# A decoder layer on eight cores: the pair results of each norm's squares are added once more on VectorE, and the ones-matmuls of the norm's sum go from four to two

## The chip, the cores and the metric

The kernel runs on the 8 cores of one Trainium2 chip. Each core runs the same program on its own part of the batch (one prompt sequence of 2048 tokens, and 16 of the 128 short sample sequences). The metric is the device time in microseconds of the slowest core.

## The reference, cut to what matters

One layer of a hybrid decoder is computed for a prompt group and a sample group with the same weights. Every sub-layer stands behind an RMS norm over the 1024 channels of a token:

```python
def rmsnorm(x, g):
    xf = x.astype(jnp.float32)
    var = jnp.mean(xf * xf, axis=-1, keepdims=True)
    return (xf * lax.rsqrt(var + EPS) * g.astype(jnp.float32)).astype(x.dtype)

def layer_forward(x, ...):
    x = x + 0.5 * swiglu(rmsnorm(x, ffn1_norm), ...)              # F1
    h = rmsnorm(x, mix_norm)                                      # M
    u_lru, gate, u_pool = split(h @ w_in)
    ...                                                           # conv, RG-LRU scan, pooling
    x = x + concat([y_lru, y_pool]) @ w_out
    x = x + cross_attend(rmsnorm(x, xattn_norm), mem_k, mem_v)    # X
    x = x + 0.5 * swiglu(rmsnorm(x, ffn2_norm), ...)              # F2
    return x
# final: rmsnorm(x, final_norm)                                   # Z
```

The widths are: d_model 1024, feed-forward 2816, 4 attention heads over 256 memory tokens.

## The kernel before

**Layout.** Activations lie transposed: channels on the 128 partitions in eight tiles (c = 0 to 7), tokens along the free axis. A core's 2048 prompt tokens are four blocks A0, A1, B0, B1 of 512 tokens, and its 128 sample tokens are block S. A norm is named by its kind and its block: F1A0 is the first feed-forward norm of block A0, MB0 the mixer norm of B0, ZS the final norm of S. There are five kinds (F1, M, X, F2, Z) and five blocks, so 25 norms.

**One norm.** `squares` writes the squares of the eight channel tiles as bf16, each on ScalarE (`square_a`, L536) or VectorE (`square_v`, L766), into a buffer `sq`: hM, yM or, for S, hS. Outside the three norms in `WHOLE` (F1A0, ZB1, ZS), `pair` (L774) then adds tiles 2 and 3 to tiles 0 and 1, and 6 and 7 to 4 and 5, one VectorE instruction for each half. `norm_sum` multiplies what is left (tiles 0, 1, 4, 5) with a 128 x 128 matrix of 1/1024, `onesm`, and accumulates in one PSUM bank: this adds over the partitions and over the tiles and gives the mean in every partition. In the profile these matmuls stand under the line of the helper `group` (L309) with `onesm` as input. ScalarE makes the scale from it, Ln (L543) and Exp (L545), and `norm_apply` (L784) on VectorE multiplies x, gain and scale into hM, hF, hS or, at the end, back into xT, two tiles at a time. Each two tiles signal on their own, and the first matmul group that reads a norm's result waits for them one after another.

**The work around it.** The feed-forward parts run as ("f1", A), ("f1", B), ("f2", A), ("f2", B); A covers blocks A0, A1 and, in f1, S; B covers B0, B1 and, in f2, S. Each is cut into thirds of the 22 hidden tiles: gate and up projections (groups of 8 matmuls, hF by weight slab), ScalarE's tanh (L530), VectorE's products (L743, L751), then the down projection (groups of 7 or 8 matmuls over a) and its addition to x on VectorE (L759). Beside it, as side work, go the mixer and the attention of each block, one block after the other, A0 then A1 beside ("f1", B), B0 then B1 beside ("f2", A), and the sample's chain. Their projections on TensorE are L309 and L429 (w_out), their additions to x L967 and L1014. Weights come as slabs of 128 x 2048 by GpSimd's DMA queue (L1030) into eight shared buffers.

**The order.** No engine chooses at run time. A planner (`Conductor.choose`) runs the whole program once with modelled times for every instruction. Every task is a generator that yields what it needs next: an engine, events, PSUM banks, a buffer, a slab, and a rank. For the engine that can start first, it takes the lowest rank among the tasks that are ready within a slack of 0.15 us (TensorE) or 0.05 us (others) of that start. The order that results is written out for all five queues, and each engine takes its queue in order and waits at semaphores. Feed-forward matmuls have the rank 5 and so fill what the side work (rank 1 or 2) leaves. The slabs' loads are placed by the same planner.

Of the kernel before, what the change touches and what calls it, by code (L numbers as in the profile page):

```python
# [9 lines left out]
ALU = mybir.AluOpType  # L10
# [5 lines left out]
WIDTH = {"A0": 512, "A1": 512, "B0": 512, "B1": 512, "S": 128}  # L16
# [8 lines left out]
WHOLE = ("F1A0", "ZB1", "ZS")  # L25
SLAB = 2048

PE, ACT, DVE, POOL, SP = "PE", "ACT", "DVE", "POOL", "SP"
# [140 lines left out]
class Program:  # L169
# [34 lines left out]
    def norm_sum(self, nid, b, sq, slot, squared): pass  # L204
# [45 lines left out]
    def down_x(self, F, t, d, b, slot): pass  # L250
    def square_v(self, nid, b, c, sq, keys): pass
    def pair(self, nid, b, sq, half, keys): pass
    def norm_apply(self, nid, gi, b, dst, rs, part, fr): pass
    def mem_apply(self): pass
    def mem_kst(self, c, slot): pass
# [36 lines left out]
class TensorProgram(Program):  # L292
# [42 lines left out]
    def norm_sum(self, nid, b, sq, slot, squared):  # L335
        C, W = self.C, WIDTH[b]
        for k in squared:
            self.pe.wait_ge(*self.ev(*k))
        ps = self.room(slot)
        tiles = range(8) if nid in WHOLE else (0, 1, 4, 5)  # L340
        self.group(ps[:, 0:W], [(C.onesm[:], sq[:, c, 0:W]) for c in tiles]).then_inc(*self.filled(slot, "sum", nid))

    def mem_sum(self, slot):
# [361 lines left out]
class VectorProgram(Program):  # L705
# [62 lines left out]
    def pair(self, nid, b, sq, half, keys):  # L768

        C, e, W = self.C, self.dve, WIDTH[b]  # L770
        for k in keys:
            e.wait_ge(*self.ev(*k))
        lo = 4 * half
        e.tensor_tensor(sq[:, lo:lo + 2, 0:W], sq[:, lo:lo + 2, 0:W], sq[:, lo + 2:lo + 4, 0:W], ALU.add).then_inc(*self.up("pair", "pair", nid, half))  # L774

    def norm_apply(self, nid, gi, b, dst, rs, part, fr):
        C, e, W = self.C, self.dve, WIDTH[b]
# [441 lines left out]
def need(eng, *keys, banks=None, slab=False, hold=(), rank=None):  # L1219
    return Need(eng, keys, banks, slab, hold, rank)  # L1220
# [154 lines left out]
def walk(E, C, K):  # L1375
# [117 lines left out]
    def summed(nid, b, sq, kind="side"):  # L1493
        if nid in WHOLE:
            squared = [at_last[nid, x] for x in (ACT, DVE) if (nid, x) in at_last]
        else:
            squared = [("pair", nid, 0), ("pair", nid, 1)]
        g = yield need(PE, *squared, banks=(kind, 1))
        slot = g.slots[0]
        E.norm_sum(nid, b, sq, slot, squared)  # L1500
        g = yield need(ACT, ("sum", nid), hold=[rs[b]])
        lo, hi = RCOL[b]
        E.norm_rstd(nid, C.rstd[:, lo:hi], hi - lo, slot, g.fr)
# [132 lines left out]
    def block(b, F, rank):  # L1636

        nid = "M" + b
        yield from squares(nid, b, C.hM8, xs(F, 2, b), hM)
        yield from summed(nid, b, C.hM8)  # L1640
        yield from products(nid, 1, b, lambda c: C.hM8[:, c, :], [("sum", nid)])
        rfr = None
# [32 lines left out]
        nid = "X" + b  # L1675
        yield from squares(nid, b, C.hM8, xs("mx", b), hM)
        yield from summed(nid, b, C.hM8)
        yield from products(nid, 2, b, lambda c: C.hM8[:, c, :], [("sum", nid)])
        for d in range(8):
# [29 lines left out]
        nid = nid_of("f2", b)  # L1709
        yield from squares(nid, b, C.hM8, xs("xa", b), hM)  # L1710
        yield from summed(nid, b, C.hM8)
        hM.give(0, ("sum", nid))
        yield from products(nid, 4, b, to_hF(b), hF_free(("f2", b[0]), b))
# [400 lines left out]
```

## Time and profile before

| | |
|---|---|
| median of 3 runs | 1414.6 us (1413.16 to 1415.77) |
| profiled execution, its own device time | 1414.7 us |
| its span, first to last instruction, on the slowest core (core 4) | 1413.0 us |
| spans of the eight cores | 1400.6 to 1413.0 us |
| TensorE busy | 1339.6 us, 95% |
| VectorE busy | 845.9 us, 60% |
| ScalarE busy | 499.6 us, 35% |
| mean granted TensorE clock, core 4 | 0.988 |

The profile is one execution, seen on core 4. Busy time is the time in which at least one instruction of the engine ran. Matmuls overlap each other in the engine's pipeline, so the mean duration of one is longer than the distance from one to the next. PE is TensorE's matmuls, PEld its weight loads, DVE VectorE, ACT ScalarE, POOL GpSimd. Names in a row are tensors of the program: output, arrow, inputs.

### The profile page before, as it was taken

How to read it: one execution, taken by the hardware profiler on the slowest of the kernel's cores; microseconds unless marked ns; L12 is line 12 of the kernel's file. 1: busy time of each engine (PE TensorE's matmuls, PEld its weight loads, DVE VectorE, ACT ScalarE, POOL GpSimd, SP SyncE). 2: the span in 40 equal slices, each digit the busy share in tenths (PEclk: the TensorE clock that was granted, in tenths of full speed). 3: DMA queues.
4: the chain of work that ended last, by engine and by line, in shares of the span. 5: the costliest groups of instructions: out<-in, count | busy, mean ns of one | idle time of the engine just before them, and what ended most of it. 6: DMA issues, size and time to landing. Idle time of an engine off the chain costs nothing.

```text
span 1413.0 us, 23739 instructions; the slowest of 8 cores (1400.6 to 1413.0 us)
## 1 busy us (share of the span) xinstructions
PE 1339.6 (95%) x7522; PEld 663.2 (47%) x7668; DVE 845.9 (60%) x1578; ACT 499.6 (35%) x940; POOL 143.3 (10%) x303
## 2 busy tenths in 40 slices
PE   3979999998999999999999999999999999999996
PEld 1545555543444444454444444444454455555553
DVE  4624454487856668556778657488555774444446
ACT  3411141125534246244537344065353351010123
POOL 1011000000010010101011111111111110000000
PEclk9999999999999999999999999999999999999998
DMA  9489734308565464664577787897979886344403
GB/s 216 94 168 217 133 61 75 56 18 144 90 105 91 74 121 83 105 105 83 106 137 126 129 148 136 143 168 110 171 136 156 139 176 149 61 68 70 68 6 135
DMA packets 44328, 161.62 MB, mean 114 GB/s; under 512 B 5296, under 2 KB 7344, under 8 KB 42672
## 3 DMA queue, kind: packets, MB, share of 16 engines
q0 software_dynamic: 38448, 137.77, 57.9%
q1 hardware_dynamic: 5760, 22.30, 4.7%
q8 instruction: 68, 1.11, 0.3%
q14 instruction: 52, 0.43, 0.1%
HBM read 286.14 MB, written 11.67 MB: 211 GB/s over the span
## 4 chain that ended last, share of the span: by engine, by line
PE 86%; DMA 8%; issue 2%; DVE 2%; ACT 0%; SPq 0%; POOL 0%; DVEq 0%; ACTq 0%; POOLq 0%
PE psb L309 82%; PE psb L429 4%; DMA slab<-wout 2%; DMA slab<-wo 1%; DMA slab<-win 1%; DMA slab<-wk 1%; DMA slab<-wq 1%; DMA xT<-x 1%; DMA slab<-cv 1%; PE psb L461 1%; DVE xT L784 1%; DVE hF L784 0%; DVE hM L784 0%; PE psb L495 0%; DVE R L828 0%
## 5 line engine op out<-in xcount | busy, mean ns | idle before, releaser
L309 PE MATMUL psb<-hF,slab 128*128 128x512 bf16 (+1 forms) x3434 | 659.6, 347 | 9.2 <-DVE hF L784 4.5
L309 PEld LDWEIGHTS psb<-hF,slab 128*128 128x128 bf16 x3520 | 313.6, 98 | 333.0 <-issue 13.2
L309 PE MATMUL psb<-a,slab 128*128 128x512 bf16 (+1 forms) x1725 | 327.1, 346 | 2.2 <-issue 0.3
L530 ACT ACTIVATE sgt<-psb 128x512 f32<-128x512 f32 (+1 forms) x220 | 116.8, 533 | 482.3 <-PE psb L309 471.4
L743 DVE SCALAR_TENSOR_TENSOR sgt<-sgt,psb 128x512 f32<-128x512 f32 (+1 forms) x220 | 132.6, 606 | 185.0 <-ACT sgt L530 184.6
L309 PEld LDWEIGHTS psb<-a,slab 128*128 128x128 bf16 x1760 | 157.2, 98 | 163.5 <-issue 1.0
L759 DVE SCALAR_TENSOR_TENSOR xT<-psb,xT 128x512 f32<-128x512 f32 (+1 forms) x240 | 143.3, 608 | 114.9 <-PE psb L309 112.2
L751 DVE TENSOR_TENSOR a<-sgt,psb 128x512 bf16<-128x512 f32 (+1 forms) x220 | 132.2, 606 | 57.7 <-PE psb L309 43.2
L309 PE MATMUL psb<-hM,slab 128*128 128x512 bf16 x626 | 144.1, 384 | 7.4 <-DVE hM L784 3.4
L309 PEld LDWEIGHTS psb<-hM,slab 128*128 128x128 bf16 x640 | 62.1, 98 | 84.9 <-issue 14.1
L536 ACT ACTIVATE hM<-xT 128x512 bf16<-128x512 f32 (+1 forms) x118 | 67.3, 603 | 87.4 <-DVE xT L967 39.8
L429 PE MATMUL psb<-yM,slab 128*128 128x512 bf16 x252 | 58.1, 386 | 4.9 <-DMA slab<-wout 4.5
L309 PE MATMUL psb<-yM,slab 128*128 128x512 bf16 x254 | 56.5, 379 | 3.3 <-DMA slab<-wo 2.5
L784 DVE SCALAR_TENSOR_TENSOR hF<-xT,gains_s,rstd 128x512 bf16<-128x512 f32 (+1 forms) x80 | 48.8, 664 | 5.1 <-ACT rstd L545 5.1
L784 DVE SCALAR_TENSOR_TENSOR hM<-xT,gains_s,rstd 128x512 bf16<-128x512 f32 x64 | 44.1, 744 | 5.1 <-ACT rstd L545 5.1
L1030 POOL DMA_DIRECT2D slab<-f2gu x44 | 23.2, 528 | 230.2 <-PE psb L309 222.3
L967 DVE TENSOR_TENSOR xT<-xT,psb 128x512 f32<-128x512 f32 (+1 forms) x40 | 24.1, 606 | 35.1 <-PE psb L429 35.1
L1030 POOL DMA_DIRECT2D slab<-f1gu x44 | 23.5, 536 | 207.0 <-PE psb L309 182.7
L1014 DVE TENSOR_TENSOR xT<-xT,psb 128x512 f32<-128x512 f32 (+1 forms) x40 | 24.1, 606 | 31.1 <-PE psb L309 31.0
L429 PEld LDWEIGHTS psb<-yM,slab 128*128 128x128 bf16 x256 | 25.2, 100 | 36.4 <-issue 8.1
L692 ACT ACTIVATE R<-psb,nmx 128x256 f32<-128x256 f32 x64 | 29.4, 481 | 32.4 <-DVE nmx L975 30.7
L309 PEld LDWEIGHTS psb<-yM,slab 128*128 128x128 bf16 x256 | 24.7, 98 | 34.0 <-issue 5.2
(160 smaller groups left out, 957.3 us busy)
## 6 DMA issues: line engine op xcount, KB each, us to landing
slab<-f1gu POOLq DMA_DIRECT2D x44, 512.0 KB, 6.3
slab<-f2gu POOLq DMA_DIRECT2D x44, 512.0 KB, 6.8
slab<-win POOLq DMA_DIRECT2D x30, 512.0 KB, 7.5
slab<-wout POOLq DMA_DIRECT2D x20, 512.0 KB, 6.6
slab<-wq POOLq DMA_DIRECT2D x20, 512.0 KB, 6.5
slab<-wo POOLq DMA_DIRECT2D x20, 512.0 KB, 6.5
slab<-ck POOLq DMA_DIRECT2D x16, 512.0 KB, 9.0
slab<-cv POOLq DMA_DIRECT2D x16, 512.0 KB, 10.2
```

The lines of the kernel that those rows point to most:

```text
L309: ins = self.pe.matmul(out, l, r, start=(i == 0), stop=(i == len(pairs) - 1))
L429: ins = self.pe.matmul(ps[:, 0:W], v[:, k, (d % 2) * 128:(d % 2) * 128 + 128], y[:, k, 0:W], start=(i == 0), stop=(i == 7))
L530: e.activation(C.sgt[i][:, 0:W], C.psb[slot[0]][:, 0:W], AF.Tanh, scale=0.5).then_inc(*self.up("tanh", "t", F, t, fl, b))
L536: e.activation(sq[:, c, 0:W], C.X[b][:, c, :], AF.Square).then_inc(*self.up("sqa", "sq", nid, c))
L692: ins = e.activation(C.P[k][:, i * 256:(i + 1) * 256], C.psb[slots[i // 2][0]][:, (i % 2) * 256:(i % 2) * 256 + 256], AF.Exp, bias=C.nmx[k ...
L743: e.scalar_tensor_tensor(s, s, 1.0, C.psb[slot[0]][:, 0:W], ALU.add, ALU.mult).then_inc(*self.taken(slot, "s", F, t, fl, b))
L751: e.tensor_tensor(C.a[:, fl, f0:f0 + W], C.sgt[i][:, 0:W], C.psb[slot[0]][:, 0:W], ALU.mult).then_inc(*self.taken(slot, "a", F, t, fl, b))
L759: e.scalar_tensor_tensor(x, C.psb[slot[0]][:, 0:W], 0.25, x, ALU.mult, ALU.add).then_inc(*self.taken(slot, "x", F, t, b, d))
L784: ins = e.scalar_tensor_tensor(x if dst is None else dst(c), x, C.gains[:, gi, c:c + 1], rs, ALU.mult, ALU.mult)
L967: e.tensor_tensor(x, x, C.psb[slot[0]][:, 0:W], ALU.add).then_inc(*self.taken(slot, "x", "mx", b, d))
L1014: e.tensor_tensor(x, x, C.psb[slot[0]][:, 0:W], ALU.add).then_inc(*self.taken(slot, "x", "xa", b, d))
L1030: self.pool.dma_start(out=self.C.slabs[i][:, 0:n], in_=src[:, 0:n]).then_inc(*self.dma("w%d" % i, "slab", key))
```

## The change

A new VectorE instruction, `four`, adds tiles 4 and 5 (the second half's pair result) to tiles 0 and 1 (the first half's), behind both pairs. `norm_sum` then takes tiles 0 and 1 only, two matmuls instead of four, and waits for `four` instead of the two pairs. This holds for the 22 norms outside `WHOLE`. The new instruction is a step of its own for the planner, on VectorE, so that the order of all queues is planned anew.

```diff
+    def four(self, nid, b, sq): pass
...
-        tiles = range(8) if nid in WHOLE else (0, 1, 4, 5)
+        tiles = range(8) if nid in WHOLE else (0, 1)
         self.group(ps[:, 0:W], [(C.onesm[:], sq[:, c, 0:W]) for c in tiles]).then_inc(*self.filled(slot, "sum", nid))
...
+    def four(self, nid, b, sq):
+
+        C, e, W = self.C, self.dve, WIDTH[b]
+        for half in range(2):
+            e.wait_ge(*self.ev("pair", nid, half))
+        e.tensor_tensor(sq[:, 0:2, 0:W], sq[:, 0:2, 0:W], sq[:, 4:6, 0:W], ALU.add).then_inc(*self.up("pair", "four", nid))
...
         if nid in WHOLE:
             squared = [at_last[nid, x] for x in (ACT, DVE) if (nid, x) in at_last]
         else:
-            squared = [("pair", nid, 0), ("pair", nid, 1)]
+            yield need(DVE, ("pair", nid, 0), ("pair", nid, 1))
+            E.four(nid, b, sq)
+            squared = [("four", nid)]
         g = yield need(PE, *squared, banks=(kind, 1))
```

## Rows read from the trace of the kernel before

**Rows 1.** The page: engines' busy time; chain that ended last, by engine.

```profile
PE 1339.6 (95%) x7522; PEld 663.2 (47%) x7668; DVE 845.9 (60%) x1578; ACT 499.6 (35%) x940; POOL 143.3 (10%) x303
...
PE 86%; DMA 8%; issue 2%; DVE 2%; ACT 0%; SPq 0%; POOL 0%; DVEq 0%; ACTq 0%; POOLq 0%
```

**Rows 2.** Stages: window, length, busy us of each engine, clock, DMA share, GB/s.

```profile
300.00:350.00 50.00, 44.66 (x233) 20.69 (x235) 36.29 (x76) 19.47 (x31) 5.27 (x10) 0.93 0.60 98
700.00:750.00 50.00, 49.54 (x267) 23.82 (x271) 40.66 (x72) 16.65 (x24) 6.33 (x12) 1.00 0.68 128
800.00:850.00 50.00, 44.20 (x256) 22.39 (x260) 23.36 (x49) 20.90 (x47) 6.86 (x13) 0.97 0.84 143
1100.00:1150.00 50.00, 48.50 (x291) 24.12 (x295) 39.87 (x72) 23.16 (x34) 6.33 (x12) 1.00 0.87 147
```

**Rows 3.** TensorE's waits: for whom, us in total, times, longest us.

```profile
PE psb L309 <- ACT hM L536: 19.3, 2, 17.9
...
PE psb L309 <- DVE hF L784: 4.5, 4, 3.2
...
PE psb L309 <- DVE hM L784: 3.4, 4, 2.1
```

**Rows 4.** The pair's line: count, duration ns min/median/max, first and last start, form.

```profile
L774 DVE TENSOR_TENSOR hM<-hM x30: 672/681/693, 197.5 to 1384.5; 128x1024 bf16<-128x1024 bf16 x30
L774 DVE TENSOR_TENSOR hS<-hS x8: 283/284/294, 31.6 to 1144.9; 128x256 bf16<-128x256 bf16 x8
L774 DVE TENSOR_TENSOR yM<-yM x6: 680/684/692, 30.4 to 1135.2; 128x1024 bf16<-128x1024 bf16 x6
```

**Rows 5.** Timeline around ZB0's sum: start us, us, engine, line, instruction [idle before].

```profile
1384.47 0.68 DVE L774 TENSOR_TENSOR hM<-hM 128x1024 bf16<-128x1024 bf16 x1
...
1386.55 1.03 PE L309 MATMUL psb<-hM,onesm 128*128 128x512 bf16 x4
1386.89 0.69 DVE L759 SCALAR_TENSOR_TENSOR xT<-psb,xT 128x512 f32<-128x512 f32 x1 [0.82 <-PE psb L309]
...
1387.41 10.06 PE L309 MATMUL psb<-a,slab 128*128 128x512 bf16 x77
```

**Rows 6.** Timeline around the narrow sum of F1S.

```profile
34.92 0.39 PE L309 MATMUL psb<-hS,onesm 128*128 128x128 bf16 x4
...
35.14 15.09 PE L309 MATMUL psb<-hF,slab 128*128 128x512 bf16 x79
```

**Rows 7.** Timeline around MA0's sum and the first use of its products.

```profile
310.07 0.68 DVE L774 TENSOR_TENSOR hM<-hM 128x1024 bf16<-128x1024 bf16 x1
...
312.15 1.03 PE L309 MATMUL psb<-hM,onesm 128*128 128x512 bf16 x4
...
318.45 0.50 PE L309 MATMUL psb<-hM,slab 128*128 128x512 bf16 x1 [2.15 <-DVE hM L784]
```

**Rows 8.** Timeline around MB0's sum.

```profile
714.30 0.68 DVE L774 TENSOR_TENSOR hM<-hM 128x1024 bf16<-128x1024 bf16 x1
...
715.23 1.02 PE L309 MATMUL psb<-hM,onesm 128*128 128x512 bf16 x4
```

**Rows 9.** Timeline of the last microseconds: VectorE's last run of products.

```profile
1400.55 8.81 DVE L784 SCALAR_TENSOR_TENSOR xT<-xT,gains_s,rstd 128x512 f32<-128x512 f32 x18
```

**Rows 10.** Timeline: the first pair from 800 us on, XS's.

```profile
800.00 0.28 DVE L774 TENSOR_TENSOR hS<-hS 128x256 bf16<-128x256 bf16 x1
```

**Rows 11.** Timeline behind a wait for a slab of wout.

```profile
806.17 0.59 PE L429 MATMUL psb<-yM,slab 128*128 128x512 bf16 x2 [2.73 <-DMA slab<-wout]
...
806.95 7.98 PE L429 MATMUL psb<-yM,slab 128*128 128x512 bf16 x29 [0.18 <-issue]
```

**Rows 12.** Timeline behind a wait for a slab of wk.

```profile
91.78 3.57 PE L309 MATMUL psb<-R,slab 128*128 128x256 bf16 x16 [6.38 <-DMA slab<-wk]
...
97.65 1.91 PE L309 MATMUL psb<-R,slab 128*128 128x256 bf16 x16
```

## The prediction

> **What bounds the kernel now.** I read the page first, for who is busy and who ended last. TensorE is busy 1339.6 of 1413.0 us and holds 86% of the chain that ended last; VectorE is busy 845.9 us, 60%; DMA waits hold 8% of the chain [rows 1]. So time taken from TensorE should show almost in full, and time given to VectorE only where VectorE is late. Then the stages. From 700 to 750 us TensorE is busy 49.54 of 50 us although VectorE stands at 40.66. From 800 to 850 it is busy only 44.20 us with VectorE at 23.36 and the DMA engines at 0.84, and from 300 to 350 44.66 us; in these two the granted clock dips to 0.97 and 0.93 [rows 2]. TensorE's own waits say for what, apart from weight slabs: the results of norms, 4.5 us for hF and 3.4 us for hM. The 17.9 us within the row of 19.3 are the wait for the first x, ahead of a norm that the change leaves alone [rows 3].
>
> **How many norms.** There are 25: F1, M, X and F2 for five blocks and Z for five. Three (F1A0, ZB1, ZS) add their squares whole and stay as they are. Of the other 22, 18 are 512 tokens wide and 4 (F1S, MS, XS, F2S) are 128 wide. The pair instructions confirm it: 30 + 6 wide and 8 narrow, two for each norm [rows 4].
>
> **What is removed.** Two of four ones-matmuls in each of the 22. A matmul's listed duration overlaps its neighbours', so the price has to be read from distances between starts. Behind the sum of ZB0 the next group starts 1387.41 - 1386.55 = 0.86 us later: 0.215 us for each of the four, 0.43 us for the two removed [rows 5]. In a narrow norm four take 35.14 - 34.92 = 0.22 us, two 0.11 [rows 6]. Gross: 18 x 0.43 + 4 x 0.11 = 7.74 + 0.44 = **8.2 us** of TensorE. The Trainium skill ("TensorE: Matmul & The Clock Gate", Back-to-back issue gap) has two figures for a 512-column matmul: some 131 ns sustained behind weight loads, and about 216 ns by a formula for the isolated gap. By the first, the gross gain would be an estimated 36 x 0.131 = 4.7 us plus the narrow ones; the trace agrees with the second.
>
> **What is added.** One VectorE add for each norm, of 128 x 1024 bf16 in place, the very form of the pair, so its duration is not an unknown: 0.68 us wide, 0.28 us narrow [rows 4]. 18 x 0.68 + 4 x 0.28 = 13.4 us, which brings VectorE from 845.9 to 859 us, 61%. It costs nothing where TensorE has other groups queued. If that cover were gone, each wide norm would lose 0.68 us plus a semaphore step and win 0.43 us.
>
> **What waits for it.** The order of every engine is fixed ahead by a planner with modelled times, and TensorE takes its queue in order: a sum placed too early blocks every matmul behind it. So I looked at how long a sum starts after its last pair ends. For ZB0 it is 1386.55 - 1385.15 = 1.40 us [rows 5]; for MA0 312.15 - 310.75 = 1.40 us [rows 7]; for MB0 only 715.23 - 714.98 = 0.25 us [rows 8]. The last I take as the bare step from VectorE to TensorE. By the same reading 17 of the 22 sums start 0.95 us or more after their pair, because the planner let a running group of matmuls end. An add of 0.68 us fits into 1.40 - 0.25 = 1.15 us; at 0.95 it misses by hundredths. At the five tight places (like MB0) the sum can go behind one more group of eight matmuls, which fills TensorE. Behind the new add on VectorE's queue stand evictions of the feed-forward parts, and TensorE waits for their banks. VectorE idles 0.82 us ahead of the eviction at 1386.89 [rows 5], more than the add is long, so the banks come free in time.
>
> **The two places where a norm is exposed.** (a) MA0, at 312 us: the first feed-forward part has ended and TensorE has only narrow down matmuls left before it waits 2.15 us for the products of this norm [rows 7]. The last pair ends at 310.75; an add right behind it ends at 311.43, and the sum can keep its place. Behind one eviction (0.69 us) and the gap ahead of it, it ends near 312.4, so up to 0.5 us late, against 0.43 us that the shorter sum gives back. Bounds here: 0 and 0.5 us off the gross count; I take 0.1, since 1.15 us are free. (b) The end. VectorE writes the last 18 products from 1400.55 us on, 8.81 us in one piece [rows 9]: eight are ZB1's, eight ZS's, and so two still belong to ZB0. If ZB0's scale comes later, more of its products slip into this tail. Bounds: 0 us, as ZB0's add has idle time to fall into, and 1.4 us, two more products slipped (2 x 0.70). I take 0.3, near the lower end, because this sum too has 1.15 us free.
>
> **What the transfers keep.** From 800 to 1150 us TensorE leaves some 15 us idle of 350 (seven windows of 50, from 44.20 busy in the first to 48.50 in the last [rows 2]), mostly for slabs. The pairs in it, from 800.00 us on [rows 10], are those of seven wide and two narrow norms: 7 x 0.43 + 2 x 0.11 = 3.2 us saved. Where a slab is asked for when TensorE frees its buffer, the load moves along and the gain stays; where the DMA engines are full, the gain becomes a longer wait. Bounds: 0 and 3.2 us lost. DMA shares of 0.84 and 0.87 there speak for neither end, so I take about half, 1.5 us.
>
> **Sum.** -8.2 + 0.1 + 0.3 + 1.5 = **-6.3 us**. The profiled execution took 1414.7 us around its span of 1413.0, and the median is 1414.6, so the forecast is 1414.6 - 6.3 = **1408.3 us**. With the bounds of the losses (0 to 0.5 + 1.4 + 3.2 = 5.1) this case reaches from 1406.4 to 1411.5.
>
> **The rivals.** The new add makes the planner write another order everywhere, and most of the other results come from this. *One new slab wait.* At 806.17 us TensorE waits 2.73 us for wout; from there 31 matmuls take until 806.95 + 7.98 = 814.93, 8.76 us, where 31 x 0.215 = 6.7 would do: 2.1 us of slow clock, 4.8 us in all [rows 11]. One such wait more leaves -6.3 + 4.8 = -1.5, 1413.1 us. Chance 0.12. *One old wait goes*, as this one may when its slab is asked for a little earlier: -6.3 - 4.8 = -11.1, 1403.5 us. Nothing in the profile prefers either of the two; as waits already stand in the most crowded places, I give this one 0.15. *The side work as the bound.* Blocks A0 to B1 run one after another beside the feed-forward, and 17 of the 22 norms lie between 308 and 1147 us. Were this chain what ends the stretch, matmuls saved in it would buy nothing, and the 4 wide and 1 narrow outside would give 4 x 0.43 + 0.11 = 1.8 us: 1412.8 us. Against it stands that TensorE has work in nearly all of this stretch (49.54 of 50 us busy [rows 2]). Chance 0.10. *Slower.* A slab comes late as wk does near 85 us: 6.38 us of wait, and then 16 matmuls of 256 and 8 of 512 columns take 97.65 - 91.78 = 5.87 us, where 16 x 0.108 + 8 x 0.215 = 3.5 would do at the full clock: 8.8 us in all [rows 12]. If the new order of slab loads on GpSimd's queue gives one such wait in the crowded stretch, where the transfers keep the 3.2 us as well, the change is -8.2 + 0.4 + 3.2 + 8.8 = +4.2, 1418.8 us. It decides from 4.6 us of new wait and slow clock on. Chance 0.08. The rest, 0.55, is the forecast. That a wait costs twice is the granted clock's doing: right after the idle 6.38 us the 16 narrow matmuls take 3.57 us, the next 16 of their kind 1.91 [rows 12], the lower and the upper of its two levels. The Trainium skill (same page, The HAM clock gate) says that an idle array is throttled to 1.2 of 2.4 GHz; the trace agrees. That the change doesn't do what it says I don't count as a case: the matmuls do go.
>
> **How the numbers follow.** About 0.2% (2.8 us) is what a measurement of this kernel can tell from no change. Faster is nearly all of the 0.55, the 0.15, and a small part of the two weak gains: 0.72. Within 0.2%: most of 0.12 and 0.10: 0.19. Slower: 0.09. Eight in ten lie from 1402.5 (through the case of the wait that goes) to 1413.5 us (through the weak gains); the slower case is left out.
>
> **What would show it.** On TensorE 44 matmuls fewer (36 wide, 8 narrow), and every changed sum followed by its next group after 0.43 us. On VectorE 22 more adds of 0.68 and 0.28 us, and its busy time near 859 us. From the last add to the sum 0.25 us or more, with no idle time on TensorE that ends with such an add. TensorE's waits for slabs from 800 to 1150 us should grow by under 3.2 us in total. The prediction is wrong if a new wait of over 2 us stands on TensorE with slow matmuls behind it, if one of the old ones is gone, or if TensorE is less busy by 8 us and the span no shorter.

## The result: 2.0% slower

The changed kernel takes 1443.0 us (median of 5 runs, 1440.96 to 1447.07). Run by turns with it, the kernel before took 1415.8 us (median of 5 runs). The ratio is 1.0200, 95% interval 1.018 to 1.0219. Some executions of any kernel here fall in a slower state of the chip (one of those five took 1562.9 us), and all ratios in this document are of fast runs alone. The forecast was 1408.3 us, with a range that ended at 1413.5 us, and slower had been given a chance of 0.09. The result lies some 29 us above the top of the range.

The page of the changed kernel, busy time of the engines, TensorE and its granted clock in 40 slices of 36 us, and the chain that ended last [rows 1]:

```profile
span 1442.2 us, 23703 instructions; the slowest of 8 cores (1427.5 to 1442.2 us)
...
PE 1342.2 (93%) x7481; PEld 666.0 (46%) x7624; DVE 861.5 (60%) x1602; ACT 501.0 (35%) x941; POOL 143.4 (10%) x303
...
PE   3879999999999999999999999999999858999996
...
PEclk9999999999999999999999999999999968999998
...
PE 83%; DMA 11%; issue 2%; DVE 2%; ACT 1%; POOL 0%; SPq 0%; DVEq 0%; ACTq 0%; POOLq 0%
```

The matmuls are gone: the weight loads, one for each matmul, fell from 7668 to 7624, by 44. VectorE stands at 861.5 us, where 859 was forecast. But DMA's share of the chain rose from 8% to 11%, and three slices of TensorE from 1118 us on read 8, 5 and 8, with the clock at 6 and 8 in the last two. The stages (columns as in [rows 2]) show the same place:

```profile
300.00:350.00 50.00, 44.40 (x232) 20.56 (x233) 36.97 (x75) 18.36 (x29) 4.75 (x9) 0.93 0.53 85
700.00:750.00 50.00, 46.83 (x243) 22.39 (x246) 37.37 (x68) 19.77 (x35) 5.27 (x10) 1.00 0.56 99
800.00:850.00 50.00, 49.69 (x235) 22.80 (x238) 32.44 (x59) 12.04 (x25) 5.27 (x10) 1.00 0.66 116
1100.00:1150.00 50.00, 45.64 (x257) 21.23 (x264) 40.20 (x67) 18.53 (x27) 5.81 (x11) 1.00 0.72 129
1137.00:1196.00 59.00, 35.91 (x257) 20.25 (x259) 26.10 (x55) 11.18 (x27) 6.32 (x12) 0.74 1.01 203
```

From 1137 to 1196 us TensorE is busy 35.91 of 59 us, so it idles 23 us, at a clock of 0.74; the kernel before was busy 57.40 us of the same stretch, at 1.00. The wait of 2.7 us for wout at 806 us [rows 11] is gone, and 800 to 850 is now full (49.69). But TensorE now waits 3.35 us for a slab of wout at 750.44 us, and 700 to 750 fell from 49.54 to 46.83. So the old wait went, as that rival had it, and another came in its place; both are far outweighed by what happens at 1140.

What TensorE does there is the end of the sample's attention, piece by piece. Its timeline (columns as in [rows 5]):

```profile
1141.93 0.62 PE L482 MATMUL psb<-slab,qS 128*32 128x256 bf16 x16 [2.17 <-DMA slab<-ck]
...
1153.83 0.62 PE L482 MATMUL psb<-slab,qS 128*32 128x256 bf16 x16 [2.54 <-DMA slab<-ck]
...
1167.38 0.62 PE L496 MATMUL psb<-slab,RS 128*32 128x256 bf16 x16 [2.06 <-ACT RS L703]
...
1171.29 1.05 PE L496 MATMUL psb<-slab,RS 128*32 128x256 bf16 x16 [3.28 <-DMA slab<-cv]
...
1186.37 1.86 PE L310 MATMUL psb<-oS,slab 128*128 128x128 bf16 x16 [2.38 <-DMA slab<-wo]
...
1190.08 0.37 PE L310 MATMUL psb<-hS,onesm 128*128 128x128 bf16 x2 [1.84 <-DVE hS L782]
1193.59 0.37 PE L310 MATMUL psb<-hF,slab 128*128 128x128 bf16 x2 [3.14 <-DVE hF L792]
...
1195.17 20.21 PE L310 MATMUL psb<-hF,slab 128*128 128x128 bf16 x136 [0.16 <-DVE hF L792]
```

Read it as a chain that runs alone: scores, values, w_o, the sum of F2S, F2S's products, and only then feed-forward matmuls again, with narrow ones first. The sample is a part of ("f2", B), and a weight slab of ("f2", B) comes free only when B0, B1 and S have all used it; four are loaded ahead. Once B0 and B1 have run through those, TensorE has nothing but the sample's chain. What each idle piece ends with matters too: of the 23 us, 14.4 end with the landing of one of the chain's own slabs (wo 6.4, ck 4.7, cv 3.3), and only the rest with results of ScalarE and VectorE. The DMA share is 1.01 in this stretch, where it was 0.78 in the kernel before, and the code loads the sample's slabs only two ahead. The first two slabs of wo are asked for at 1168.56 and 1169.08 us, and TensorE starts on them at 1175.85 and 1178.94. Group 4 of the chain's scores started at 1071.58 us in the kernel before and starts at 1141.93 here.

### The profile page after: what moved, and what is told of

Read it like the earlier page. It is cut to its first block, busy times and chain, and to the rows that moved or that the text cites. A ratio compares the mean times of both kernels' runs of the same rounds, so it can differ in the third digit from the quotient of the medians.

```text
span 1442.2 us, 23703 instructions; the slowest of 8 cores (1427.5 to 1442.2 us)
## 1 busy us (share of the span) xinstructions
PE 1342.2 (93%) x7481; PEld 666.0 (46%) x7624; DVE 861.5 (60%) x1602; ACT 501.0 (35%) x941; POOL 143.4 (10%) x303
## 4 chain that ended last, share of the span: by engine, by line
PE 83%; DMA 11%; issue 2%; DVE 2%; ACT 1%; POOL 0%; SPq 0%; DVEq 0%; ACTq 0%; POOLq 0%
PE psb L310 79%; PE psb L430 4%; DMA slab<-win 2%; DMA slab<-wo 2%; DMA slab<-wout 2%; DMA slab<-cv 2%; DMA slab<-ck 1%; DMA slab<-wk 1%; DMA xT<-x 1%; DVE hF L792 1%; PE psb L462 1%; DVE xT L792 1%; DMA R<-mem 0%; DMA slab<-wq 0%; DVE hM L792 0%
## 5 line engine op out<-in xcount | busy, mean ns | idle before, releaser
L310 PE MATMUL psb<-hF,slab 128*128 128x512 bf16 (+1 forms) x3442 | 667.2, 350 | 12.7 <-DVE hF L792 8.1
```

Of the source, the lines that this page charges most:

```text
L310: ins = self.pe.matmul(out, l, r, start=(i == 0), stop=(i == len(pairs) - 1))
```

## Following the delay back to its first microsecond

Starts of the sample's steps on TensorE, before and after, each the first row of that step: w_out 735.14 and 750.44; sum of XS 803.06 and 826.86; scores of group 1 857.28 and 891.12, of group 2 912.36 and 998.13, of group 3 999.09 and 1075.09. So the chain is 15 us late at 735, 34 us at group 1, 86 us at group 2, and still 76 us at group 3. The jump of 52 us has one place. The kernel before, between the transposes of group 1's output and group 2's scores:

```profile
910.10 0.61 PE L504 MATMUL psb<-ident_b,RS 128*128 128x128 bf16 x8
...
910.97 0.28 DVE L1008 COPY oS<-psb 128x256 bf16<-128x256 bf16 x1
912.36 0.62 PE L481 MATMUL psb<-slab,qS 128*32 128x256 bf16 x16
```

The same three steps in the changed kernel:

```profile
945.36 0.61 PE L505 MATMUL psb<-ident_b,RS 128*128 128x128 bf16 x8
...
991.65 0.28 DVE L1016 COPY oS<-psb 128x256 bf16<-128x256 bf16 x1
...
998.13 0.62 PE L482 MATMUL psb<-slab,qS 128*32 128x256 bf16 x16
```

A copy of 0.28 us waits 45 us. It is the only one of the four that does: from the start of their transposes on, the others start 1.1 to 1.6 us later. Its inputs are there at 946 us; what stands ahead of it on VectorE's queue is block B1's work (convolution, scans, gating) and the feed-forward's evictions. In the code the evictions have rank 0, the block 1 and the sample 2, so at this place the copy comes last. B1's scans on VectorE start at 965.74 us in the kernel before and at 966.21 here: this work did not move. At 911 us the copy was ahead of it, and 34 us later it falls into it.

## The experiments

Each kernel ran by turns with the kernel before on the same chip. Ratios are to that kernel, with 95% intervals; 0.1% is 1.4 us. The line numbers in the experiments' rows are some lines higher than those of the changed kernel.

| run | order of the queues | instructions | ratio | interval |
|---|---|---|---|---|
| 1 | before's | change's | 0.9982 | 0.9967 to 0.9997 |
| 2 | after's | before's | 1.0257 | 1.0242 to 1.0271 |
| 3 | before's | two matmuls, no add | 0.9979 | 0.9967 to 0.9990 |
| 4 | before's | add and four matmuls | 1.0021 | 1.0008 to 1.0033 |
| 5 | new | change's in all norms but XS | 1.0049 | 1.0036 to 1.0063 |
| 6 | new, sample's chain at rank 1 | change's | 0.9982 | 0.9966 to 0.9998 |
| 7 | new, sample's chain at rank 1 | before's | 0.9968 | 0.9957 to 0.9979 |
| 8 | new, slack 0.1 for 0.15 | before's | 1.0060 | 1.0041 to 1.0079 |
| 9 | new, add inside the pair's step | change's | 0.9968 | 0.9958 to 0.9977 |
| 10 | new, sample's chain at rank 1 | change's but F1A1, F1S | 0.9943 | 0.9929 to 0.9958 |
| 11 | new | change's but F1A1, F1S | 1.0163 | 1.0146 to 1.0180 |
| 12 | new, sample's copies at rank 0 | change's | 1.0054 | 1.0035 to 1.0073 |

### Order or instructions (runs 1 to 4)

The planner walks the program with the cost of one version, and the queues are then written with the instructions of the other. `Planned` is what the planner counts, `Program` what the engines get; the values are those of run 1. Run 2 has them the other way round, run 3 has ADD False and TWO True in `Program`, run 4 True and False:

```diff
+class Planned(Estimate):
+    ADD, TWO = False, False
...
 class Program:
+    ADD, TWO = True, True
```

Run 1, the change's instructions in before's order, the add right behind the second pair:

> The change's instructions (22 adds, 44 matmuls fewer) put into the order of the kernel before: each add stands right behind its second pair, every other queue is as it was. Theory A (the loss is the new order: the sample's chain comes a quarter of its attention later and TensorE runs dry at the switch to the last feed-forward part): about 1408 us, between 1405 and 1415, and no dry stretch near 1150 us. Theory B (the loss is the add's latency: 22 norms each stall TensorE by something over 1 us wherever they stand): 1435 us or more, with TensorE waiting for the new add.

Run 2, the instructions of the kernel before in the changed kernel's order:

> The work of the kernel before (no adds, four matmuls in each sum) in the order of the changed kernel. Theory A: as slow as the changed kernel or some us slower, 1440 to 1452 us, with TensorE dry from about 1150 to 1195 us. Theory B: near the kernel before, 1410 to 1420 us, as the adds are gone.

Run 3, before's order and two matmuls without the add. Tiles 4 and 5 of the pair results, half the squares, are left out of the mean:

> Order of before, two matmuls instead of four in 22 sums, and no add: half of the squares is left out of each of these sums, so the outputs are not the reference's. It measures the removal alone. By the prediction's gross price -8.2 us less what the transfers keep: 1406 to 1409 us in both theories; less gain, 1411 or more, would say that waits for slabs take the saved time. Against the run with the adds in the same order it gives the price of the adds: 0 to 1 us by the prediction, over 20 by theory B.

Run 4, before's order, the add, and four matmuls as before; tiles 4 and 5 are counted twice in the mean:

> Order of before, the 22 adds run and all four matmuls kept: tiles 4 and 5 are then counted twice, so the outputs are not the reference's. It measures the add alone. The waits seen on TensorE for the add when half of the matmuls are gone were 3.7 to 4.4 us on every core, so I expect 2 to 5 us more than before (1.0015 to 1.0035). By the prediction, under which the add is covered nearly everywhere: 0 to 1 us.

Run 2 settles the question: the old work in the new order is 2.6% slower, the new work in the old order 0.2% faster. In the new order the change's instructions, adds included, are worth 1.0257 - 1.0200 = 0.57%, 8.1 us, with an interval of some 3.4 us to either side; the gross count was 8.2. In the old order they are worth 2.6 us (run 1), and without the add 3.0 us (run 3), where run 3 had been expected to gain 6 to 9. Where the rest may go can be read from TensorE's waits, in one profile of each kernel. For slabs, averaged over the eight cores, they are 18.0 us in the kernel before, 23.1 in run 3 and 21.4 in run 1. So -8.2 + 5.1 = -3.1 for run 3, measured -3.0. In run 1 TensorE waits in addition for the add, 3.7 to 4.4 us on each core; -8.2 + 3.4 + 3.9 = -0.9, measured -2.6 with an interval of 2.1 us to either side. Run 4 shows the add's price without the matmuls' gain: +3.0 us (interval 1.1 to 4.7), with 3.55 us of such waits. Run 1 against run 3 gives 0.4 us for the same adds, but with 2.7 us to either side. Both fit a price of 1 to 3 us in this order, and the runs do not say it closer. Two rows of TensorE's waits in run 1 (columns as in [rows 3]):

```profile
PE psb L316 <- DMA slab<-win: 5.8, 4, 2.8
...
PE psb L316 <- DVE hM L791: 3.0, 4, 0.8
```

L791 is the add. An order that was written without it leaves it no room at four of the norms in hM on this core, at up to 0.8 us each.

### Which delay (runs 5 to 8)

Run 5 leaves the first late norm of the sample's attention as it was, with four matmuls, and plans anew:

```diff
+    return nid != 'XS'
```

> The change as it was, planned anew, in 21 norms instead of 22: XS, the narrow norm before the sample's attention, stays as it was. Its two small matmuls and one 0.28 us add are worth under 0.5 us. Theory A: the planner writes another order, the sample's chain need not slip, so the time may move by 10 us or more from the changed kernel's, to 1405 to 1425 us. Theory B: 1/22 of the loss goes, about 1442 us.

One narrow norm of 22 moves the time by 1.5%, 21 us, though its own work is 0.11 us of TensorE. F2S's sum stands at 1170.60 us against 1190.08. The traces of run 5 and of the changed kernel show the same instructions in the same order up to 817 us, where XS is summed in run 5.

Runs 6 and 7 give the sample's chain the rank of the blocks:

```diff
-    K.begin(sample(), (2,))
+    K.begin(sample(), (1,))
```

> The changed kernel with one number of the planner changed: the sample's chain gets rank 1, that of the blocks' side work, instead of 2, so that it isn't put off behind them. No instruction is added or removed. Theory A (TensorE ran dry because the sample's chain came late): the dry stretch before the last feed-forward part goes, F2S's sum stands before 1120 us, and the time falls from 1.02 of before to 0.990 to 0.998 of it. Theory B (something in the change other than the order costs the time): still 1.01 or more.

> The kernel before with the same number changed (rank 1 for the sample's chain), as the partner of the run above. Theory A: the kernel before was not dry at the switch, so little changes, 0.995 to 1.003 of before; and the run above lies under this one by the price of the instructions, 3 to 8 us. Theory B: the run above lies over this one.

With the chain at rank 1, F2S's sum stands at 1137.41 us with the change (it was expected before 1120) and at 1107.53 without, and the loss of 2% is gone. But run 6 was to lie 3 to 8 us under run 7, and it lies 0.14% over it, 2 us, with some 2.7 us to either side: in these two orders the change gains nothing. The next section has a reason. Run 8 leaves all work and all ranks and alters only the planner's tie rule for TensorE:

```diff
-        slack = 0.15 if eng == PE else 0.05
+        slack = 0.1 if eng == PE else 0.05
```

> The kernel before, with the work untouched and the planner's slack on TensorE 0.10 us instead of 0.15. If any small disturbance of the plan can throw the sample's chain a slot back, this alone costs 0.7 to 1.5%, with idle time on TensorE between about 1135 and 1170 us. If the kernel before is robust and only the new add breaks its order: within 0.3% of before.

The unchanged work loses 0.6% in an order of its own, somewhat under the 0.7 to 1.5% expected, and its end is the same: F2S's sum at 1174.81 us, and from 1130 to 1185 us TensorE is busy 45.65 of 55 us, at a clock of 0.84:

```profile
1130.00:1185.00 55.00, 45.65 (x316) 26.19 (x314) 34.47 (x70) 22.89 (x42) 5.84 (x12) 0.84 0.85 179
```

### The second loss, and a step less for the planner (runs 9 to 11)

Run 6 should have gained more than the 2.6 us that it did, as its feed-forward no longer runs dry. Its early part holds another wait (4.2 us), which the changed kernel has too. TensorE at the memory norm, changed kernel:

```profile
53.70 1.86 PE L310 MATMUL psb<-R,onesm 128*128 128x256 bf16 x8 [3.79 <-ACT R L552]
```

and the kernel before:

```profile
54.53 1.03 PE L309 MATMUL psb<-R,onesm 128*128 128x256 bf16 x8 [0.17 <-issue]
```

The sum has moved ahead of feed-forward groups that stood before it (88 wide hF matmuls ahead of it instead of 104), and ScalarE's squares, which wait for the DMA of the memory input until 50.89 us, are not there. The norms planned just before it are F1A1 and F1S. Runs 10 and 11 keep these two at four matmuls:

```diff
+    return nid not in ('F1A1', 'F1S')
```

> The change with the sample's chain at rank 1, in 20 norms: F1A1 and F1S at the start keep four matmuls and no add. In the order that results, the sum of the memory's norm stands behind 104 wide and 32 narrow feed-forward matmuls as in the kernel before, instead of 88 and 16. Theory A': the second part of the loss is that this sum, placed early, waits some 4 us for ScalarE's squares of the late memory input, with slow matmuls behind it. Then the wait goes and the time is 4 to 7 us under that of the 22 norms at rank 1: 0.993 to 0.996 of before. If instead the change itself saves nothing, it stays at 0.998.

> The same 20 norms, with the sample's chain at rank 2 as in the changed kernel. Theory A': the memory wait is gone but the dry stretch before the last feed-forward part stays, so the time is 4 to 7 us under the changed kernel's 1.02: 1.014 to 1.018. If the two losses were one, it would fall below 1.005.

The wait fell to 1.02 and 0.56 us. Run 10 against run 6 is 0.9943 against 0.9982, 5.5 us; run 11 against the changed kernel is 1.0163 against 1.0200, 5.2 us. From 0 to 120 us TensorE is busy 89.41 us in run 10, and 85.60 in the changed kernel. Run 10 is 8.1 us faster than the kernel before. Much of that is the rank: against run 7, which has the same rank and the old instructions, it is 0.25%, 3.5 us, faster, with some 2.6 us to either side.

Run 9 keeps all 22 norms and the sample's rank. The add is issued in the planning step of the second pair instead of one of its own, so that nothing is put between them:

```diff
         E.pair(nid, b, sq, half, squared)
+        halves[nid] = halves.get(nid, 0) + 1
+        if halves[nid] == 2:
+            E.four(nid, b, sq)
```

> The whole change in 22 norms, with the add issued right behind the second pair in that pair's planning step, and the order planned anew with the sample's rank as it was. The instructions are the changed kernel's. In this order the sample's chain ends before the last feed-forward part needs it, and the memory's sum stands in its late place. Theory A: near before, 0.994 to 1.002, no dry stretch. Theory B (the instructions cost the time): about 1.02.

F2S's sum is at 1153.15 us, TensorE is busy 99.11 of the 100 us from 1100, and the memory norm waits for nothing:

```profile
1100.00:1200.00 100.00, 99.11 (x623) 51.06 (x622) 70.47 (x129) 35.23 (x61) 10.03 (x19) 1.00 0.78 156
```

This is the change as asked for, 4.5 us faster than before, and as fast as run 7, which has the rank and not the change. Whether the merged step matters by itself, or only as one more order, this run doesn't say; run 8 shows how much an order alone can do.

### The copy by itself (run 12)

All else as in the changed kernel, one rank altered:

```diff
-            yield need(DVE, ("oturn", ai))
+            yield need(DVE, ("oturn", ai), rank=(0,))
```

> The whole change in all 22 norms, the sample's chain at its own rank 2; only the sample's small VectorE copies behind the transposes of its attention groups (0.28 us, from a PSUM bank into oS) get rank 0 in the planner instead of 2, and the order is planned anew. Theory, that the copy put off behind the VectorE work of block B0 (945.97 to 991.65 us in the changed kernel) is what set the sample's chain back: the copy stands within 2 us of its transposes, the second group's scores start before 960 us instead of 998.13, the sum of F2S before 1160 us instead of 1190.08, and TensorE is busy for over 95 of the 100 us from 1100. The memory norm's wait of 3.8 us at 53.70 us stays, since nothing ahead of it is changed. The time should be that of the run with the sample's chain at rank 1, 0.998, or up to 1.003. Rival, that the chain is late for want of VectorE and TensorE as a whole, and would be held up at its next step: the ratio stays above 1.01. A third, that any new order would do as well as the next: any ratio from 0.995 to 1.02, with the copy at its place and the chain late all the same.

The VectorE work that the copy waits for is block B1's, not B0's: the scans that start at 966.21 us are the fourth and last set, and B0's start at 792.26 to 799.32 us.

The copy, and group 2's scores behind it:

```profile
943.49 0.61 PE L511 MATMUL psb<-ident_b,RS 128*128 128x128 bf16 x8
...
944.98 0.28 DVE L1025 COPY oS<-psb 128x256 bf16<-128x256 bf16 x1
...
949.12 0.62 PE L488 MATMUL psb<-slab,qS 128*32 128x256 bf16 x16 [0.70 <-DMA slab<-ck]
```

1.0054 against 1.0200, 1.46%, some 21 us: this hangs on the rank of four copies of 0.28 us, of which only the first had been put off by more than 1.6 us. The theory of the copy holds in its main point, and the rival that VectorE or TensorE were short as a whole falls. The third, that any other order would do as well, does not fit either: on TensorE, VectorE, ScalarE and GpSimd the two kernels' traces show the same instructions (names and shapes) in the same order up to 944.98 us, and this copy is the first that differs. All that changed behind it in the order came from the rank of these copies. Three of its numbers were missed. F2S's sum is at 1168.19 us, not before 1160; TensorE is busy 91.67 of the 100 us from 1100, not over 95; and the ratio lies above 1.003. The chain still takes 36 us from group 2's scores (962.29) to their transposes (998.25), where the kernel before takes 29. A later VectorE step of rank 2, the reciprocal of the softmax's sums, now stands behind the same work of B1: its input is complete at 972.27 us, and it starts at 991.86.

```profile
972.06 0.21 ACT L699 ACTIVATION_READ_ACCUMULATOR RS<-psb,nmx 128x1 f32 x1
...
991.86 0.17 DVE L998 RECIPROCAL rec<-den 128x4 f32<-128x4 f32 x1
```

So part of the delay moved on to a later step of the same rank. The memory norm's wait is there as expected, 3.85 us, and by runs 10 and 11 it is worth some 5 us of these 7.6. The other 3 or so probably lie in what is left of the dry stretch:

```profile
1150.00:1200.00 50.00, 41.73 (x297) 24.43 (x296) 24.19 (x56) 11.68 (x27) 5.28 (x10) 0.90 0.96 193
```

## Why the prediction was wrong, point by point

**The matmuls removed: right.** 44 fewer, and the last changed sum is followed by its next group after 1417.96 - 1417.53 = 0.43 us, half of the 0.86 in [rows 5]. Run 2 against the changed kernel gives 8.1 us, where 8.2 was counted; the adds' waits are in it, and with 3.4 us to either side the closeness is partly luck.

```profile
1417.53 0.59 PE L310 MATMUL psb<-hM,onesm 128*128 128x512 bf16 x2
...
1417.96 2.32 PE L310 MATMUL psb<-a,slab 128*128 128x512 bf16 x10
```

**The adds: the duration right, the waits for them not.** They take 0.68 and 0.29 us, as the pairs do [rows 4]:

```profile
L782 DVE TENSOR_TENSOR hM<-hM x15: 680/682/693, 203.9 to 1415.5; 128x1024 bf16<-128x1024 bf16 x15
L782 DVE TENSOR_TENSOR hS<-hS x4: 292/292/293, 37.6 to 1189.5; 128x256 bf16<-128x256 bf16 x4
L782 DVE TENSOR_TENSOR yM<-yM x3: 682/683/693, 31.7 to 1129.1; 128x1024 bf16<-128x1024 bf16 x3
```

The sum had 0.1 us for MA0 and 0.3 us for the tail. In the changed kernel's own order those two are as small as that: MA0's products are waited for 2.15 us as before, and the tail is again 18 products and 8.80 us [rows 7, 9]; one wait for an add is left, 1.84 us at 1190.08 us, inside the dry stretch. But no wait that ends with an add was forecast, and in before's order there are 3.9 us of them (run 1); what they cost is 3.0 us by run 4 and 0.4 by run 1 against run 3. "It costs nothing where TensorE has other groups queued" holds only in an order that puts them there.

**What the transfers keep: too small.** 1.5 us was taken, with 3.2 as the upper bound, all that is saved between 800 and 1150 us. Run 3 has 5.1 us more of slab waits, as means over the cores: 3.3 more from 800 to 1150 us (11.1 against 7.8), 1.6 more from 300 to 800 (5.3 against 3.7) and 0.2 more ahead of that. So in the crowded stretch of run 3 the transfers keep everything, and they keep some where the prediction counted on none. With the adds in it (run 1) the waits from 800 to 1150 us are 9.1 us, only 1.3 more than before, so the full loss is one order's and not a rule.

**The step that failed: the price of a new order.** The prediction saw that the add makes the planner write another order everywhere. Its sum of -6.3 us has no term for that, and among its rivals the dearest is one slab wait with its slow clock, 8.8 us [rows 12], with a chance of 0.08. Measured, the order costs 2.57%, 36 us (run 2). Taken apart with runs 11 and 12: about 21 us hang on the rank of the sample's copies, 5 us on the memory norm's sum, and some 10 us are left, to which the rest of the sample's delay probably belongs; each part was measured in an order of its own, and they need not add up. The sign that the prediction named for being wrong, a new wait of over 2 us with slow matmuls behind it, is there in the dry stretch.

**The rival of the side work asked the right question of the wrong strand.** It asked whether the side work of blocks A0 to B1 could be what ends the stretch, priced that as a smaller gain (-1.8 us), and gave it 0.10, since TensorE had other work. It did not ask this of the sample, whose last norm F2S stands at 1146.51 us in the kernel before, with a wait for w_o ahead of it at 1140.44 (1.24 us). What it missed is what happens once the cover is used up: the feed-forward holds four slabs ahead, and beyond them a delay of the chain is idle time of TensorE, and what it does in between runs at a slower clock. In the dry stretch the matmuls of w_o take 1.86 us for 16, where 1.06 us is their time elsewhere (853.77 us, the same form). The granted clock there goes between its two levels of 1.2 and 2.4 GHz: 0.74 is the mean of the 59 us, and from 1169 to 1199 us it reads 0.50. It fell while TensorE stood idle in pieces, 2.06 us ahead of 1167.38 and 3.28 us ahead of 1171.29.

```profile
1169.00:1199.00 30.00, 14.84 (x133) 12.23 (x134) 7.30 (x25) 6.27 (x14) 4.66 (x10) 0.50 0.92 155
```

The Trainium skill ("TensorE: Matmul & The Clock Gate", The HAM clock gate) has an array that is left idle drop to the lower of the two levels, and the trace agrees.

**What the profile of before could have shown.** That order was near its own edge: run 8, with no change of work, brings F2S's sum 28 us later and with it a dry stretch. The rows that tell are the starts of each step of the chain of lowest rank, against the time at which the work of the higher ranks fills VectorE. The prediction read neither.

**Not settled.** Why the chain is 15 us late at 735 us already, and 24 us at XS, is not taken apart. Run 5 shows that XS's own planning step is enough to move the chain's end by 20 us, not by which tie. On the chip VectorE idled 0.86 us ahead of an eviction at 947.80 us, with the copy ready; that the planner's modelled times had no such gap is a guess at why the copy stood behind it. How much of the dry stretch is the chain's own steps and how much is its slabs, loaded two ahead, no run separates.

## What to carry to other kernels

In a kernel whose queues are written out by a planner, a small edit has two prices, its instructions and its new order; run the new instructions in the old order and the old instructions in the new one before you judge either. Follow the chain of lowest rank step by step through the trace, and find where it becomes a condition for the work that covers it. Short steps on which such a chain hangs should go first on their engine: here one copy of 0.28 us, put off by 45 us, had some 21 us of the whole kernel hanging on it (run 12), and once it went first, a later short step of the chain was put off by 20.

## What the runs showed of the hardware

One core of each pair (0 and 1, 2 and 3, 4 and 5, 6 and 7) ends 8 to 15 us ahead of the other in the profiles of the kernel before, the changed kernel and run 12, with the same program. In run 12:

```profile
core 0: 1405.8 us, clock 0.987
core 1: 1419.5 us, clock 0.985
core 2: 1416.6 us, clock 0.988
core 3: 1404.9 us, clock 0.984
core 4: 1420.5 us, clock 0.981
core 5: 1405.8 us, clock 0.988
...
```

In the kernel before the even cores took 1409.8 to 1413.0 us with 20.5 to 22.9 us of slab waits, the odd ones 1400.6 to 1404.5 us with 12.8 to 15.9; which core of a pair is the later one changes from run to run, as here. Since the metric is the slowest core, slab waits weigh more in it than a mean over the cores shows. What the two share was not tested.
